# Query weights loaded during the mixing, short last batches, and the mixing done in halves

## What was changed

In memory: two query tiles of 1 MB each have a space of their own, and six lie over pieces 2, 3, 0, 1, 4 and 5; a tile holds two query blocks. The rows of the last norm get a space that exists in the mixing already. The ring has the same 12 buffers in another order: four of its own first, then pieces 6, 7, 2, 3, 0, 1, 4, 5, of which the last six are filled with expert rows only when the queries whose weights lie there are done.

In `mix_phase`: SP issues tile 0, the keys, tiles 1 to 3, after YA tiles 4 and 5 and the rows of the last norm, after YB tiles 6 and 7. Gates, sums, turns, copies and norm go by halves of 512 features, and the output product goes by quarters: both column halves with the blocks of half 0, then both with those of half 1. The norm's three passes become two fused ones a half.

In `experts_phase`: no loads are left. Scores 0 and 1 come before query 2. A batch is activated right behind its own dots. The last 8 slots form batches of 2, 2, 1, 1, 1, 1. All 128 slots and ALPHA times h1 go through TensorE, and the norm reads the accumulator. The output is stored in two halves. The new function `query(n)` is the old loop's body.

```diff
-            for n in range(2):
-                load_query(sp, k, io, n)
+            load_query(sp, k, io, 0)
             sp.dma_start(k["keys"][:], io["keys"].rearrange("c (n e) -> c n e", e=N_KEYS)).then_inc(k["keys_in"], 16)
-            for n in range(2, QUERY_BUFS):
-                load_query(sp, k, io, n)
+            for i in range(1, 4):
+                load_query(sp, k, io, i)
+            sp.wait_ge(sig["ya"], 1)
+            for i in range(4, 6):
+                load_query(sp, k, io, i)
+            sp.dma_start(k["gain2"][:], row_bcast(io["ln2_g"])).then_inc(k["norm2_in"], 16)
+            sp.dma_start(k["bias2"][:], row_bcast(io["ln2_b"])).then_inc(k["norm2_in"], 16)
+            sp.wait_ge(sig["yb"], NH)
+            for i in range(6, 8):
+                load_query(sp, k, io, i)
...
-            act.wait_ge(sig["mt"], 1)
-            nc.scalar.copy(mT[:], TP[:].rearrange("p a (b t) -> p (a b) t", t=OWN)).then_inc(sig["mT"], 1)
+            for i in range(NH):
+                act.wait_ge(sig["mt"], i + 1)
+                nc.scalar.copy(mT[:, 4 * i:4 * i + 4, :], TP[:, i].rearrange("p (b t) -> p b t", t=OWN)).then_inc(sig["mT"], 1)
             act.wait_ge(sig["var"], 1)
             nc.scalar.activation(std[:], std[:], ACT.Sqrt).then_inc(sig["std"], 1)
-            act.wait_ge(sig["ht"], 1)
-            nc.scalar.copy(k["h1T"][:], TP[:].rearrange("p a (b t) -> p (a b) t", t=OWN)).then_inc(sig["h1T"], 1)
-            act.wait_ge(sig["h1T"], 1)
+            for i in range(NH):
+                act.wait_ge(sig["ht"], i + 1)
+                nc.scalar.copy(k["h1T"][:, 4 * i:4 * i + 4, :], TP[:, i].rearrange("p (b t) -> p b t", t=OWN)).then_inc(sig["h1T"], 1)
+            act.wait_ge(sig["h1T"], NH)
...
-            pe.wait_ge(sig["on"], OWN_CHUNKS)
             for i in range(OWN_CHUNKS):
+                pe.wait_ge(sig["on"], i + 1)
                 for m in range(PAIRS):
                     last = nc.tensor.transpose(TP[:, i, m * P:(m + 1) * P], k["O"][i][:, m * P:(m + 1) * P], k["ident"][:])
-            last.then_inc(sig["t"], 1)
+                last.then_inc(sig["t"], 1)
...
-            last.then_inc(sig["yb"], 1)
+                last.then_inc(sig["yb"], 1)
+
+            def turn(i, src):
+                for b in range(4 * i, 4 * i + 4):
+                    last = nc.tensor.transpose(TP[:, i, (b - 4 * i) * P:(b - 4 * i + 1) * P], src[:, b * P:(b + 1) * P], k["ident"][:])
+                return last
+
+            def out(c, i):
+                for b in range(4 * i, 4 * i + 4):
+                    last = mm(MX[:, c, :], mT[:, b, :], WO[:, b, c * 512:(c + 1) * 512], start=b == 0, stop=b == DB - 1)
+                return last
+
             pe.wait_ge(sig["merged"], 1)
-            for b in range(DB):
-                last = nc.tensor.transpose(TP[:, b // 4, b % 4 * P:(b % 4 + 1) * P], MB[:, b * P:(b + 1) * P], k["ident"][:])
-            last.then_inc(sig["mt"], 1)
+            turn(0, MB).then_inc(sig["mt"], 1)
             pe.wait_ge(sig["mT"], 1)
             pe.wait_ge(wo_in, 16)
-            for c in range(NH):
-                for b in range(DB):
-                    last = mm(MX[:, c, :], mT[:, b, :], WO[:, b, c * 512:(c + 1) * 512], start=b == 0, stop=b == DB - 1)
-            last.then_inc(sig["mix"], 1)
-            pe.wait_ge(sig["h1"], 1)
-            for b in range(DB):
-                last = nc.tensor.transpose(TP[:, b // 4, b % 4 * P:(b % 4 + 1) * P], k["h1"][:, b * P:(b + 1) * P], k["ident"][:])
-            last.then_inc(sig["ht"], 1)
+            out(0, 0)
+            pe.wait_ge(sig["merged"], 2)
+            turn(1, MB).then_inc(sig["mt"], 1)
+            out(1, 0)
+            pe.wait_ge(sig["mT"], 2)
+            out(0, 1).then_inc(sig["mix"], 1)
+            out(1, 1).then_inc(sig["mix"], 1)
+            for i in range(NH):
+                pe.wait_ge(sig["h1"], i + 1)
+                turn(i, k["h1"]).then_inc(sig["ht"], 1)
...
-            dve.wait_ge(sig["t"], 1)
             for i in range(OWN_CHUNKS):
+                dve.wait_ge(sig["t"], i + 1)
                 cols = slice(i * CHUNK, (i + 1) * CHUNK)
                 tt(oT[:, :, cols], TP[:, i, :].rearrange("p (h t) -> p h t", t=CHUNK), k["Z"][:, :, cols], ALU.mult).then_inc(sig["oT"], 1)
...
-            dve.wait_ge(sig["yb"], 1)
-            tt(halves(MB), YB[:], k["merge_gates"][:, D:].rearrange("p (a b) -> p a b", a=NH), ALU.mult).then_inc(sig["mb"], 1)
             dve.wait_ge(sig["ma"], 1)
-            dve.wait_ge(sig["mb"], 1)
-            tt(MB[:], MB[:], MA[:], ALU.add).then_inc(sig["merged"], 1)
-            dve.wait_ge(sig["mix"], 1)
-            ch.step(nc.vector.scalar_tensor_tensor(out=halves(k["h1"]), in0=halves(k["h_own"]), scalar=ALPHA, in1=MX[:], op0=ALU.mult, op1=ALU.add))
+            for c in range(NH):
+                cols = slice(c * 512, (c + 1) * 512)
+                dve.wait_ge(sig["yb"], c + 1)
+                tt(MB[:, cols], YB[:, c, :], k["merge_gates"][:, D + c * 512:D + (c + 1) * 512], ALU.mult).then_inc(sig["mb"], 1)
+                dve.wait_ge(sig["mb"], c + 1)
+                tt(MB[:, cols], MB[:, cols], MA[:, cols], ALU.add).then_inc(sig["merged"], 1)
+            h = lambda i: k["h1"][:, i * 512:(i + 1) * 512]
+            stt = nc.vector.scalar_tensor_tensor
+            for c in range(NH):
+                dve.wait_ge(sig["mix"], c + 1)
+                ch.step(stt(out=h(c), in0=k["h_own"][:, c * 512:(c + 1) * 512], scalar=ALPHA, in1=MX[:, c, :], op0=ALU.mult, op1=ALU.add))
+                ch.mark(nc.vector.bn_stats(stats[:, c, :], h(c)))
+            ch.wait()
+            ch.step(nc.vector.bn_aggr(mv[:], stats[:]))
+            nc.vector.tensor_scalar(std[:], mv[:, 1:2], LN_EPS, None, ALU.add).then_inc(sig["var"], 1)
             dve.wait_ge(norm_in, 32)
-            layer_norm(nc, dve, ch, k["h1"], (stats, mv, std, gain, bias), sig["var"], sig["std"]).then_inc(sig["h1"], 1)
-            dve.wait_ge(sig["h1"], 1)
-
-
...
-def load_query(sp, k, io, n):
-    u = n % QUERY_BUFS
-    sp.dma_start(k["w_query"][u][:], io["w_query"][n].rearrange("p (b c) -> p b c", c=P)).then_inc(k["w_query_in"][u], 16)
+            ch.step(stt(out=h(0), in0=h(0), scalar=mv[:, 0:1], in1=gain[:, 0:512], op0=ALU.subtract, op1=ALU.mult))
+            dve.wait_ge(sig["std"], 1)
+            ch.step(nc.vector.reciprocal(std[:], std[:]))
+            stt(out=h(0), in0=h(0), scalar=std[:], in1=bias[:, 0:512], op0=ALU.mult, op1=ALU.add).then_inc(sig["h1"], 1)
+            ch.step(stt(out=h(1), in0=h(1), scalar=mv[:, 0:1], in1=gain[:, 512:], op0=ALU.subtract, op1=ALU.mult))
+            stt(out=h(1), in0=h(1), scalar=std[:], in1=bias[:, 512:], op0=ALU.mult, op1=ALU.add).then_inc(sig["h1"], 1)
+            dve.wait_ge(sig["h1"], NH)
+
+
+def load_query(sp, k, io, i):
+
+    sp.dma_start(k["w_query"][i].rearrange("p (n f) -> p n f", n=2), io["w_query"][2 * i:2 * i + 2].rearrange("n p f -> p n f")).then_inc(k["w_query_in"][i], 16)
...
+    SHORT = (2, 2, 1, 1, 1, 1)
+    SIZES = (4,) * ((SLOTS - sum(SHORT)) // 4) + SHORT
+    batches = [range(sum(SIZES[:b]), sum(SIZES[:b + 1])) for b in range(len(SIZES))]
+    end_of = {b.stop - 1: n for n, b in enumerate(batches)}
+    HALF_SLOT = K // 2 - 1
...
-        ROWS = k["rows"] + [ph.sb(f"rows{r}", [P, 2 * D])[:] for r in range(RING - len(k["rows"]))]
+        own_rows = [(ph.sb(f"rows{r}", [P, 2 * D])[:], 0) for r in range(4)]
+
+        shared = [(k["rows"][r], 0 if i < 2 else 2 * (i - 2) + 6) for i, r in enumerate((6, 7, 2, 3, 0, 1, 4, 5))]
+        ROWS = [r for r, _ in own_rows + shared]
+        after_query = [q for _, q in own_rows + shared]
+        RING = len(ROWS)
...
-            for n in range(WBUF, NQ):
-                sp.wait_ge(sig["q_raw"], n - WBUF + 1)
-                load_query(sp, k, io, n)
-            sp.dma_start(gain[:], row_bcast(io["ln2_g"])).then_inc(norm_in, 16)
-            sp.dma_start(bias[:], row_bcast(io["ln2_b"])).then_inc(norm_in, 16)
-            sp.wait_ge(sig["out"], 1)
-            sp.dma_start(io["out"], OUT[:]).then_inc(out_stored, 16)
-            sp.wait_ge(out_stored, 16)
+            for i in range(NH):
+                sp.wait_ge(sig["out"], i + 1)
+                sp.dma_start(half(io["out"], i), half(OUT, i)).then_inc(out_stored, 16)
+            sp.wait_ge(out_stored, 16 * NH)
...
+                elif after_query[s]:
+                    pool.wait_ge(sig["q_raw"], after_query[s])
...
+            query(0)
+            query(1)
+            scores(0)
+            scores(1)
+            query(2)
+            for n in range(3, NQ):
+                query(n)
+                scores(n - 1)
             scores(NQ - 1)
...
+            pe.wait_ge(sig["alpha"], 1)
...
+            pe.wait_ge(sig["alpha"], 1)
+            for c in range(NH):
+                nc.tensor.matmul(ACC[:, c, :], ALPHAS[:], half(k["h1"], c), start=True, stop=False)
+            for s in range(SLOTS):
```

(42 more changed lines are left out.)

101 lines of the change are left out of this document (29 added, 72 removed).

## The program it belongs to

```python
merged = sigmoid(gate_pool) * y_a + sigmoid(gate_delta) * y_b
h = layer_norm(ALPHA * h + merged @ w_out, ln1_g, ln1_b)
# experts: 8 heads, 128 + 128 keys, the best 16 of each, then the best 16 of the pairs
q = (h @ wq).reshape(n_tok, 8, 256)
s1, s2 = q[..., :128] . sub_k1, q[..., 128:] . sub_k2
v1, i1 = top_k(s1, 16); v2, i2 = top_k(s2, 16)
score, ci = top_k(v1[:, None] + v2[None, :], 16)
idx = i1[ci // 16] * 128 + i2[ci % 16]        # 16 experts a head, 128 a token
act = gelu(u_tab[idx] . h) * softmax(score)
out = layer_norm(ALPHA * h + sum(act * v_tab[idx]), ln2_g, ln2_b)
```

## Where the time went without the edit

| | |
|---|---|
| three runs, slowest core | 1084.73, 1090.44, 1093.0 us; median 1090.44 |
| the profiled execution | 1084.99 us |
| its span on the slowest core, core 5 | 1083.3 us |
| spans of the 8 cores | 1067.0 to 1083.3 us |
| mean granted TensorE clock, core 5 | 0.888 |
| busy in the span: PE, DVE, ACT, POOL | 807.5, 560.3, 231.7, 310.5 us |
| bytes moved by the core | 200.68 MB, of which 134.23 by POOL's indirect DMAs |

### Profiler output for the unedited kernel

The page is one execution under the profiler, slowest core; times in us unless marked ns, Lnnn a source line. Parts: engine busy times, 40 slices in busy tenths (PEclk is TensorE's granted clock), DMA queues, the critical chain, the costliest instruction groups (busy, mean ns, idle before and its releaser), DMA issues. The chain is left out here.

```text
span 1083.3 us, 14215 instructions; the slowest of 8 cores (1067.0 to 1083.3 us)
## 1 busy us (share of the span) xinstructions
PE 807.5 (75%) x5576; PEld 594.8 (55%) x5576; DVE 560.3 (52%) x1162; ACT 231.7 (21%) x499; POOL 310.5 (29%) x292
## 2 busy tenths in 40 slices
PE   1599999997774594899988685576667766666764
PEld 0489999996674584888863385332223322222222
DVE  5835455455474162666652263637465655644444
ACT  2532222222210031233330011312121212121111
POOL 3700000003120004788940031133333333333220
PEclk9999999999896696999999887788888888889897
DMA  6111111114844361111168069999999999999990
GB/s 179 59 42 40 41 57 40 46 53 100 186 138 147 93 208 43 36 39 38 36 242 291 0 224 334 322 300 332 339 338 345 331 341 336 341 339 339 340 332 20
DMA packets 58040, 200.68 MB, mean 185 GB/s; under 512 B 22502, under 2 KB 31334, under 8 KB 40054
## 3 DMA queue, kind: packets, MB, share of 16 engines
q0 software_dynamic: 18432, 134.23, 36.5%
q1 hardware_dynamic: 39542, 65.55, 20.4%
HBM read 194.21 MB, written 5.55 MB: 184 GB/s over the span
## 5 line engine op out<-in xcount | busy, mean ns | idle before, releaser
L1476 PE MATMUL peer_acc<-kT,peer_diag 128*128 128x512 f32 x176 | 94.9, 701 | 47.0 <-ACT peer_diag L1509 47.0
L1476 PE MATMUL peer_acc<-vT,peer_diag 128*128 128x512 f32 x168 | 89.8, 695 | 39.1 <-ACT peer_diag L1509 39.1
L1476 PE MATMUL peer_acc<-peer_rows,peer_diag 128*128 128x512 f32 x160 | 83.9, 685 | 36.5 <-ACT peer_diag L1509 36.5
L1509 ACT ACTIVATE peer_diag<-const_ident,peer_act 128x128 f32<-128x128 f32 x126 | 40.6, 390 | 318.3 <-DVE peer_act L1571 311.6
L1476 PEld LDWEIGHTS peer_acc<-kT,peer_diag 128*128 128x128 f32 x176 | 38.9, 227 | 102.5 <-ACT peer_diag L1509 55.6
L1562 DVE SCALAR_TENSOR_TENSOR vT<-vT,h_own 128x1024 f32<-128x1024 f32 x44 | 53.4, 1224 | 73.2 <-DMA vT<-in_peer_uv,peer_idx 73.1
L1476 PEld LDWEIGHTS peer_acc<-vT,peer_diag 128*128 128x128 f32 x168 | 36.6, 224 | 92.1 <-ACT peer_diag L1509 47.4
L1449 POOL DMA_INDIRECT kT<-in_peer_uv,peer_idx x44 | 46.6, 1060 | 129.2 <-PE peer_acc L1476 112.0
L1562 DVE SCALAR_TENSOR_TENSOR kT<-kT,h_own 128x1024 f32<-128x1024 f32 x44 | 53.3, 1224 | 57.3 <-DMA kT<-in_peer_uv,peer_idx 57.2
L1476 PEld LDWEIGHTS peer_acc<-peer_rows,peer_diag 128*128 128x128 f32 x160 | 34.5, 222 | 85.7 <-ACT peer_diag L1509 44.0
L436 PE MATMUL kv_m<-hT_hi,kv_wl 128*128 128x260 f32 x480 | 77.4, 284 | 0.0
(11 more groups left out here) (322 smaller groups left out, 1465.2 us busy)
## 6 DMA issues: line engine op xcount, KB each, us to landing
w_kv<-in_w_kv SPq DMA_DIRECT2D x16, 512.0 KB, 3.9
own_wg<-in_w_gates SPq DMA_DIRECT2D x8, 1024.0 KB, 5.5
w_query<-in_w_query SPq DMA_DIRECT2D x16, 512.0 KB, 7.6
w_own<-in_w_own SPq DMA_DIRECT2D x10, 512.0 KB, 6.7
own_w<-in_w_own SPq DMA_DIRECT2D x10, 512.0 KB, 6.7
ln_x<-in_x SPq DMA_DIRECT2D x8, 512.0 KB, 4.3
vT<-in_w_branches SPq DMA_DIRECT2D x1, 4096.0 KB, 20.4
mix_w_out<-in_w_out SPq DMA_DIRECT2D x1, 4096.0 KB, 14.1
```

What stands on the lines that cost most here:

```text
L1476: last = nc.tensor.matmul(ACC[:, c, :], DIAG[n % DIAGS][:], ROWS[s % RING][:, D + c * 512:D + (c + 1) * 512], start=n == 0, stop=n == len( ...
L1509: nc.scalar.activation(DIAG[n % DIAGS][:], k["ident"][:], ACT.Copy, scale=ACTV[:, s:s + 1]).then_inc(sig["diag"], 1)
```

## On the chip

Run time went down by 3.8%.

The changed kernel takes 1048.6 us (median), the kernel before beside it 1087.6: the ratio is 0.962, with a 95% interval from 0.956 to 0.969. Forecast were 1052 us, with a range from 1036 to 1067. The profiled execution of after took 1049.8 us (span 1048.0), that of before 1085.0 (span 1083.3). The ratios, and the medians and differences from here on, leave out the executions in which the cores of one die ran longer at a lower clock: here one of four, of 1083.2 us, without which the changed kernel's median is 1047.4.

What follows compares the result with a forecast made beforehand. The prediction took the byte stream of expert-row gathers as the bound; 10.2 + 0.3 + 13.8 - 2 + 12.9 = 35.2 us off 1085.0 (profile) or 1090.4 (median) gave 1049.8 or 1055.2, stated as 1052, range 1036 to 1067.

Steps and rivals of the forecast that it cites:

- Step 1: Mixing in halves: less waiting before YB, up to the output product and to the last turned copy; 10.2 us gained.
- Step 2: First indices: scores 1 before query 2 remove a VectorE wait, so the first gather is issued 0.3 us earlier.
- Step 3: Query weights and norm rows loaded during the mixing: 4.65 MB leave the gathers' stream, 13.8 us gained.
- Step 4: Start of the gathers: a recurring ScalarE wait delays slot 12, a DMA hole of 4 us; 2 us taken off.
- Step 5: Batches activated right behind their own dots, more work on TensorE: off the bound, costed at nothing.
- Step 6: The tail: only slot 127 left after the last dot, 13.0 us instead of 25.9, a gain of 12.9.
- A: Rival in the stream: bytes not the bound, or the cover at the start lost; 1058 to 1066 us, chance 0.20.
- B: Rival in the stream: gathers run faster, 342 GB/s instead of 336; 1043 us, chance 0.13.
- C: Rival in the stream: TensorE at half clock becomes the bound; 1102 us, 1.6% slower, chance 0.02.
- D: Rival in the mixing: loads delay first queries or output weights, taking back up to 15 us; 1056 to 1067, chance 0.05.

Runs made afterwards that it cites:

- e2: The kernel before with only the mixing done in halves: 1078.0 us, ratio 0.992 to the kernel before.
- e10: The changed kernel with only the query tiles, weight loads, norm rows and ring order of before: 1064.9 us beside 1086.3 for the kernel before.
- e5: The changed kernel run again unedited, on another chip: 1047.7 us beside 1081.3 for the kernel before.
- e1: The kernel before with only the query weights and last norm's rows loaded in the mixing, and the new ring order: 1073.1 us beside 1086.0.
- e6: The changed kernel with each batch activated one batch later, as before: 1053.7 us, ratio 0.973 to the kernel before.
- e3: The kernel before with only the end changed (batches, ALPHA product, norm from the accumulator, two stores): 1073.8 us, ratio 0.988.
- e4: The changed kernel with 5.24 MB of query weights loaded again during the gathers and used for nothing: 1066.7 us, ratio 0.981.

## Looking back

### Why the prediction was right, and where it was not

**Step 1** had the right mechanism: YB's start 0.4 us earlier (0.5 said), 15.55 us to the end of the output product (15.4 said), 6.8 to the last copy (6.4 said). That is 9.6 us of the 10.2, and e2 alone gives 9.35. What it missed is the clock beside it. It took 0.43 us a record for YB and the product, from core 5 of before, and as the worst case a cold start of the product; in the profiled execution of after half the cores ran both at 0.81 and lost 7 of the 10 us. The mean over the eight cores is 6.65, and on the slowest core, core 6, the way to the first gather is only 3.2 us shorter than on core 5 of before. So the step's size held on cores at full clock and failed on the cores that set the time here.

**Step 2**: from the first query to the first gather 16.5 us became 15.8 on cores at full clock, 0.7 instead of 0.3.

**Step 3**: 13.8 said; e10 against e5 gives 14.5 (on different chips), e1 10.8 (the kernels of its job all lie some 3 us high), before to after 13.5. The loads were through before 615 us on core 5 (613 said), and nothing in the mixing waited for them.

**Step 4** failed as a price. The wait did recur (2.1 to 9.2 us in after), but slot 12 was issued 26 to 36 us behind the first gather, and twelve slots last 37.4 (12 at 3.12). The step added the old 11.4 us to the queries; the new ones were shorter, and no core went past the cover. Its own terms also gave less than it took: without the wait it had 7 to 8 us from the last query (648) to slot 12 (655 to 656), and from queries at 660 that is about 668, a hole of 1 us and not of 4. The 2 us taken off were not lost. The Trainium skill (Runtime: NRT & Kernel Launch, Instruction fetch mechanics) has each sequencer fetch its next page over a queue of its own, mostly hidden. The trace of after agrees as far as no such packet lies in its four waits; that it has no hole is due to the cover.

**Step 5**: nothing, as said; e6 holds 401.4 against 401.15.

**Step 6**: 13.0 said for what is left, 12.0 measured: 2.2 from the last dot to its matmuls, 2.0 for these (2.3 said), 4.7 for the norm (4.75) and 3.1 to the end (3.6). e3 alone gives 12.3. Against the mean of before, 24.3, that is 12.3; core 5 with its 25.9 was among the three longest, so part of 12.9 was the choice of the core.

**The sum.** From the slowest core of before (core 5) to that of after (core 6): mixing to the first gather 3.2, stretch 15.5, tail 13.7, and YA starts 2.9 earlier, together 35.3, with rounding. The sum said 10.5, 11.8 and 12.9. So the equal 35.2 is luck: a mixing that fell 7 short, and a stream, tail and start that gave 7 more. The start is none of the change's doing. The stated 1052 leaned to the median of before, which lay higher than its profile; the changed kernel's median lay below its own.

**Rivals.** A falls by e4 and e10. B: the stream held 338 or 339 GB/s on every core, where before had 335 and 342, so it did not get faster. The Trainium skill (DMA: Bandwidth & Descriptors, Specifications) gives a limit of about 358 GB/s of HBM for each core. The gathers stayed under it over 300 us; the weights did not over a short time, 403 GB/s on core 5 of after from 600 to 610 us. C: the clock in the stream is 0.85 as before, and the DMA engines stay at 0.99. D: no load came late.
